# Gate and up products of a mixture of experts, computed by groups of 32 token rows on four column tiles of TensorE

## The chip, the cores and the metric

The kernel runs on one core of one Trainium2 chip, in one launch. The metric is the device time of that launch in microseconds (us). Three runs of the kernel before took 718.66, 719.11 and 720.58 us; the median is 719.11 us. The engines are named as the profile names them: PE is TensorE's matrix multiplication, PEld its loading of stationary operands, DVE is VectorE, ACT is ScalarE, POOL is GpSimd and SP is SyncE.

## The reference

One layer of an encoder, applied to 256 prompt tokens and 512 sample tokens (768 rows of 1024 numbers). A recurrent group and a spatial gating group come first; the change lies in the mixture of experts behind them. Each token goes to 2 of 16 experts:

```
for e in range(N_EXPERTS):                      # 16
    hdn = silu(t @ w1[e]) * (t @ w3[e])         # gate 1024x512, up 1024x512
    out = out + gate[:, e:e + 1] * (hdn @ w2[e])    # down 512x1024
```

`gate` is zero for the experts that were not chosen, so only the rows of the tokens that chose an expert have to be computed. A normalisation, a gated product with per-layer inputs and a last normalisation follow. All numbers are fp32.

## The kernel before, in words

The kernel is written out engine by engine: each engine has its own program, and semaphores alone order the engines among each other. What stands earlier in an engine's program is done earlier, so a wait holds up all that stands behind it on that engine.

The experts are worked off in 16 **rounds**, one for each expert, `main_round(i, par)` with r = 2 i + par. The first two rounds are written out, the others run in a loop of two rounds. A round has room for CAP = 160 tokens. `table` holds the number of tokens of each expert (`count`), which each engine that needs it reads at run time. An expert with more than 160 tokens would get a further round at the end.

**Inputs.** POOL gathers the rows of the tokens (L688) as quarter rows of 256 numbers, in groups of 32 tokens, into `xq`; DVE turns them in 32x32 blocks (`turn_rows`, L1809, five instructions of 128x256) into `xT`, where the 1024 inputs lie on 128 partitions times 8 chunks k and the tokens along the row. SP loads the weights of gate, up and down into slots of `ring`, 2 MB each, two rounds ahead: gate and up of a slot when PE has finished the gate and up products that used it (`gu_full`), down when the down products are finished (`yhi_full`, `thi_full`).

**Gate and up on PE.** `hidden` (L1035): for each of the four chunks f of 128 hidden units, 8 matmuls for gate and 8 for up, with a 128x128 block of weights stationary and n token columns streamed; n is 128, or 160 where `count` is over 128 (`by_size`). Hidden units come out on partitions, tokens along the row. An fp32 matmul shows in the trace as two records, so 64 matmuls are 128 records.

**Between.** In two halves of two chunks f: ACT applies silu to gate (`silu_half`, L1358), DVE multiplies by up (`hid_half`, L1871, and L1872 for the 32 columns over 128), ACT rounds the product to the reduced fp32r format (`hid_high_half`, L1364 and L1366), DVE computes the remainder (L1874, L1876). Each of these steps waits for the one before it on the other engine.

**Down on PE.** `down` (L1044 to L1046): hidden activations stationary, down weights streamed, three fp32r products for each chunk (high by high, high by low, low by high), 24 matmuls of 512 columns into banks 6 and 7. The order is half 0 into both banks, then half 1 into both banks. Where `count` is over 128, `further_down` (L1053, L1056) does the 32 rows above 128. For the products, ACT has to round the down weights (`down_high`, L1373, eight instructions) and DVE has to compute their remainders (`split_down`, L1883, eight instructions).

**Output.** `y_out`: ACT and DVE copy the result out of the banks (L1380, L1389 on ACT, L1889 to L1896 on DVE) and ACT issues the store to `y_scratch`: 96 rows where `count` is at most FEW = 96, else 128, and the rows over 128 apart.

The order in a round is, on PE: gate and up, down, further down. On ACT: down_high, silu and rounding of half 0, the same of half 1, y_out. On DVE: split_down, hid_half 0, turn_rows for the next round, hid_half 1, y_out (in the rounds with par = 0 as well as par = 1). The lines of the change are L208 (`silu`), L550 to L554 (`load_weights`), L1029 to L1107 (PE), L1354 to L1367 (ACT), L1813 (four memsets on DVE, once, ahead of round 0) and L1867 to L1877 (DVE).

## Time and profile before

| what | value |
|---|---|
| median of three runs | 719.11 us |
| the profiled execution's own time | 718.94 us |
| its span (first to last instruction) | 717.2 us |
| PE busy | 688.1 us, 96% of the span |
| DVE, ACT, POOL busy | 460.5, 301.6, 172.3 us |
| gate and up products (L1035), share of the chain that ended last | 32% |
| down products (L1044, L1045, L1046), share of it | 4% + 4% + 4% |
| mean transfer rate over the span | 237 GB/s |

The profile shows one execution. Its span leaves 1.7 us of the execution's time outside. The rounds of the experts fill the stretch from 277 to 623 us after the span's start. A busy PE is a PE with a matmul in flight; it is not by that at its peak. The granted clock is the share of the full TensorE clock that the chip gave in a stretch: 1.00 is 2.4 GHz and 0.50 is 1.2 GHz; its mean over the span is 0.991.

### The profile page before, as it was taken

The numbers are of one execution on the slowest core, as the hardware profiler recorded it, in microseconds if no ns is written. First come the engines' busy times: TensorE is split into PE (matmuls) and PEld (weight loads), VectorE is DVE, ScalarE is ACT, GpSimd is POOL, SyncE is SP. The second block draws the span as 40 slices with busy tenths as digits, with TensorE's granted clock in tenths as the row PEclk, the third lists the DMA queues.
The fourth block names the chain that finished last, engine by engine and source line by source line (L and its number), as shares of the span: only waits on it lengthen the run. The fifth ranks groups of instructions, "written<-read, shape, count | busy, mean of one in ns | idle before, by whom it ended". The sixth has DMA issues, their size and how long they took to land.

```text
span 717.2 us, 11839 instructions
## 1 busy us (share of the span) xinstructions
PE 688.1 (96%) x4352; PEld 594.0 (83%) x4353; DVE 460.5 (64%) x835; ACT 301.6 (42%) x550; POOL 172.3 (24%) x218
## 2 busy tenths in 40 slices
PE   6999999999999987999999999999999999989996
PEld 4987777688788856899998988999999999758885
DVE  5863998795654578655653553666665656687664
ACT  6608768672502232423441331334334333284243
POOL 4475110042001006221122202221122220046320
PEclk9999999999999998999999999999999999999999
DMA  9927974402215174978998686789999999363302
GB/s 319 302 59 248 273 193 162 177 0 104 103 57 237 59 294 155 401 295 326 380 353 315 218 371 251 284 337 353 373 392 364 345 315 386 138 206 118 118 29 89
DMA packets 51106, 170.32 MB, mean 237 GB/s; under 512 B 8585, under 2 KB 20393, under 8 KB 46970
## 3 DMA queue, kind: packets, MB, share of 16 engines
q1 hardware_dynamic: 42096, 143.10, 54.0%
q0 software_dynamic: 5424, 14.77, 6.5%
q10 hardware_dynamic: 3546, 11.91, 4.2%
q8 instruction: 26, 0.43, 0.2%
q14 instruction: 14, 0.11, 0.0%
HBM read 144.14 MB, written 24.05 MB: 234 GB/s over the span
## 4 chain that ended last, share of the span: by engine, by line
PE 87%; DVE 6%; ACT 3%; issue 1%; DMA 1%; POOL 0%; ACTq 0%; POOLq 0%; DVEq 0%
PE bank L797 35%; PE bank L1035 32%; PE bank L1044 4%; PE bank L1045 4%; PE bank L1046 4%; PE bank L777 2%; PE bank L845 1%; PE bank L1056 1%; PE bank L1053 1%; PE bank L785 1%; DMA regT<-y_scratch,slots 1%; DVE regX_r L1643 1%; ACT regR L1198 1%; PE bank L769 1%; PE bank L969 0%
## 5 line engine op out<-in xcount | busy, mean ns | idle before, releaser
L797 PE MATMUL bank<-ring_r,regT_r 128*128 128x512 f32 (+1 forms) x648 | 161.5, 384 | 1.6 <-ACT regR L1198 1.6
L797 PEld LDWEIGHTS bank<-ring_r,regT_r 128*128 128x128 f32 x648 | 117.5, 188 | 25.9 <-issue 3.4
L688 POOL DMA_INDIRECT regT<-n_scratch,idsi x80 | 75.1, 938 | 238.2 <-DVE regT L1809 106.5
L1035 PEld LDWEIGHTS bank<-regT,ring 128*128 128x128 f32 x1024 | 123.6, 194 | 2.7 <-issue 2.1
L1035 PE MATMUL bank<-regT,ring 128*128 128x128 f32 (+1 forms) x1024 | 123.9, 284 | 1.9 <-issue 1.9
L1035 PEld LDWEIGHTS bank<-regN,ring 128*128 128x128 f32 x1024 | 121.7, 191 | 0.7
L1035 PE MATMUL bank<-regN,ring 128*128 128x128 f32 (+1 forms) x1024 | 121.8, 281 | 0.0
L797 PE MATMUL bank<-regT_r,ring_r 128*128 128x256 f32 (+1 forms) x256 | 65.0, 343 | 2.1 <-POOL ring_r L653 2.1
L641 POOL TENSOR_SCALAR small<-small 128x1 f32<-128x1 f32 (+1 forms) x26 | 10.0, 384 | 181.7 <-ACT regN L1194 97.4
L797 PEld LDWEIGHTS bank<-regT_r,ring_r 128*128 128x128 f32 x256 | 45.3, 195 | 7.5 <-DVE h_r L1527 2.2
L1045 PE MATMUL bank<-ring_r,regR_r 128*128 128x512 f32 x128 | 49.9, 390 | 0.0
L1358 ACT ACTIVATE regR<-bank 128x320 f32<-128x320 f32 x32 | 13.8, 431 | 78.9 <-PE bank L1035 78.9
L1194 ACT ACTIVATE regN<-h 128x1024 f32<-128x1024 f32 x23 | 24.3, 1059 | 52.4 <-DVE h L1656 32.1
L797 PE MATMUL bank<-h_r,ring_r 128*128 128x512 f32 (+1 forms) x128 | 43.7, 342 | 0.0
L1883 DVE TENSOR_TENSOR ring_r<-ring,wsT_r 128x512 fp32r<-128x512 f32 x32 | 20.7, 689 | 29.1 <-ACT wsT_r L1373 29.1
L797 PE MATMUL bank<-ring_r,h_r 128*128 128x512 f32 x96 | 37.4, 389 | 0.0
L1380 ACT ACTIVATE regN<-bank 128x512 f32<-128x512 f32 x16 | 9.6, 598 | 63.5 <-PE bank L1046 63.5
L1871 DVE TENSOR_TENSOR regR<-regR,bank 128x256 f32<-128x256 f32 x32 | 13.4, 420 | 34.8 <-ACT regR L1358 34.4
L1373 ACT ACTIVATE wsT_r<-ring 128x512 fp32r<-128x512 f32 x32 | 18.4, 622 | 37.1 <-issue 22.5
L1889 DVE COPY regN<-bank 128x512 f32<-128x512 f32 x16 | 11.1, 692 | 34.6 <-PE bank L1046 34.6
L797 PE MATMUL bank<-ring_r 128*128 128x512 f32 x96 | 30.4, 398 | 1.2 <-DVE regX_r L1643 1.2
L470 POOL TENSOR_TENSOR ring_r<-ring,ring_r 128x1024 fp32r<-128x1024 f32 x12 | 28.9, 2446 | 6.9 <-ACT ring_r L462 6.9
(331 smaller groups left out, 1189.1 us busy)
## 6 DMA issues: line engine op xcount, KB each, us to landing
ring<-in_w_exp_down SPq DMA_DIRECT2D x16, 2048.0 KB, 14.6
ring<-in_w_exp_gate SPq DMA_DIRECT2D x16, 2048.0 KB, 8.4
ring<-in_w_exp_up SPq DMA_DIRECT2D x16, 2048.0 KB, 14.3
ring<-in_w_in SPq DMA_DIRECT2D x3, 2048.0 KB, 12.0
y_scratch<-zeros SPq DMA_DIRECT2D x4, 1408.0 KB, 12.6
y_scratch<-regN ACTq DMA_DIRECT2D x11, 384.0 KB
h<-in_x_sample SPq DMA_DIRECT2D x8, 512.0 KB, 9.7
y_scratch<-zeros SPq DMA_DIRECT2D x4, 1024.0 KB, 10.7
```

Of the source, the lines that this page charges most:

```text
L470: engine.tensor_tensor(ringR[:, lo, c], ring[:, lo, c], ringR[:, hi, c].bitcast(F32), ALU.subtract).then_inc(lo_ready[unit], 1)
L688: nc.gpsimd.indirect_dma_start(moe["xq", par][0:n, a, :], None, quarters, bass.IndirectOffsetOnAxis(ap=ids[0:n, :], axis=0)).then_inc(gath ...
L777: q = nc.tensor.transpose(ps(name)[:src.shape[1], at:at + n], src, ident[0:n, 0:n])
L797: q = nc.tensor.matmul(out, a[i], b[j], start=(k == n == 0), stop=(k == len(terms) - 1 and n == 2))
L1035: q = nc.tensor.matmul(bank[b][:, col:col + n], slot3(s)[:, k, f * P:(f + 1) * P], moe["xT", par][:, k, 0:n], start=(k == 0), stop=(k == K ...
L1044: nc.tensor.matmul(out[:, :], x_high, high, start=(f == 0), stop=False)
L1045: nc.tensor.matmul(out[:, :], x_high, low, start=False, stop=False)
L1046: q = nc.tensor.matmul(out[:, :], x_low, high, start=False, stop=(f == F4 - 1))
L1194: nc.scalar.activation(ntok[:, i, :], h[:, i, :], ACT.Square, accum_out=dst).then_inc(done, 1)
L1358: nc.scalar.activation(silu[:, 2 * half:2 * half + 2, :], bank[2 * half][:, :].rearrange("p (f s) -> p f s", f=2)[:, :, 0:CAP], ACT.Silu). ...
L1373: nc.scalar.activation(down_hi[f][j], down_part(par, f, j), ACT.Copy).then_inc(down_high_done, 1)
L1883: V.tensor_tensor(down_low(par, f, j), down_part(par, f, j), down_hi[f][j].bitcast(F32), ALU.subtract).then_inc(down_low_done, 1)
```

## The change

The roles of the operands of gate and up are exchanged. The tokens of a round are cut into **groups** of 32, and a group's 32 token columns of `xT` become the stationary operand (`group`, new L1051). The weights are streamed: 256 columns for each matmul, 128 of gate and the same 128 of up, which lie in neighbouring slots. The array is divided into four column tiles of 32 columns (`tile_position=(0, lo)`); tile f computes the hidden units f*128 to f*128+127. A group is 8 chunks k times 4 tiles, 32 matmuls. Tokens now come out on partitions (32 for each tile) and hidden units along the row.

Groups 0, 1 and 2 are always computed, group 3 only where `count` is over 96, group 4 only where it is over 128. The order on PE is 0, 1, 3, 2, 4. Where a group is left out, PE raises its semaphore at once (`fourth_full`, `fifth_full`), and the other engines work on what lies in the bank.

Between gate/up and down there are now four **units**: groups 0 and 1 together, group 3, group 2, group 4. For each, ACT applies silu (`silu_unit`, new L1369), DVE multiplies by up in place (new L1879) and turns the result in 32x32 blocks, one instruction for each group (`turn_unit`, new L1883), so that hidden units lie on partitions again; then ACT rounds (`high_unit`, new L1374) and DVE computes the remainder (`low_unit`, new L1889). DVE does all four units in one stretch, ahead of `turn_rows`.

The turned hidden units lie on partition p and chunk c as unit 4p + c, so the down weights are loaded in that order: 16 KB in one piece for each partition in place of four pieces of 4 KB.

Down waits for the first three units together and then does all 12 matmuls into bank 6 and all 12 into bank 7. The gate and up slots are free for the next load when `gu_full`, `fourth_full` and `fifth_full` are all there. The four memsets of banks 0 to 3 (L1814) go.

On PE, in a round of the loop, the end of gate and up and the start of down before (bank numbers as the program has them; regT_53 is `xT`, ring_49 the weights, regR_r_58 the hidden activations):

```order
L1065 COMPARE_AND_BRANCH [waits hid_done]
L1035 MATMUL bank2<-regT_53,ring_49 128x128 x8
L1035 MATMUL bank3<-regT_53,ring_49 128x128 x8
L1035 MATMUL bank2<-regT_53,ring_49 128x128 x8
L1035 MATMUL bank3<-regT_53,ring_49 128x128 x8
L1065 UNCONDITIONAL_BRANCH
...
L1044 MATMUL bank6<-wsT_r_62,regR_r_58 128x512 [waits hid_done]
L1045 MATMUL bank6<-ring_r_50,regR_r_58 128x512
```

and the same place on PE in the changed kernel, from the start of the round's gate and up to the start of its down:

```order
L1051 MATMUL bank0<-ring_49,regT_53 32x256 [waits ring_in2,ring_in1]
L1051 MATMUL bank0<-ring_49,regT_53 32x256 x63
L1089 COMPARE_AND_BRANCH
L1089 UNCONDITIONAL_BRANCH
L1051 MATMUL bank2<-ring_49,regT_53 32x256 x32
L1091 UNCONDITIONAL_BRANCH
L1051 MATMUL bank1<-ring_49,regT_53 32x256 x32
L1094 COMPARE_AND_BRANCH
...
L1061 MATMUL bank6<-wsT_r_62,regR_r_58 128x512 [waits hid_done]
```

The wait for the previous use of a bank ahead of each half of gate and up is gone; the wait for the hidden activations ahead of down stands behind three or more groups, and there is no second one in the middle of down.

On DVE, in a round of the loop, between split_down and y_out before (regR holds silu and hid, regT is `xq` and `xT`):

```order
L1868 ISA
L1871 TENSOR_TENSOR regR<-regR,bank 128x256 [waits silu_done]
L1872 TENSOR_TENSOR regR<-regR,bank 128x2x32
L1874 TENSOR_TENSOR regR_r<-regR,regR_r 128x256 [waits hid_high]
L1876 TENSOR_TENSOR regR_r<-regR,regR_r 128x2x32 [waits more_high]
L1809 STREAM_TRANSPOSE regT<-regT 128x8x32 [waits gathered0]
L1809 STREAM_TRANSPOSE regT<-regT 128x8x32 x4
L1868 REGISTER_ALU
L1871 TENSOR_TENSOR regR<-regR,bank 128x256 [waits silu_done]
L1872 TENSOR_TENSOR regR<-regR,bank 128x2x32
L1874 TENSOR_TENSOR regR_r<-regR,regR_r 128x256 [waits hid_high]
L1876 TENSOR_TENSOR regR_r<-regR,regR_r 128x2x32 [waits more_high]
```

and the same place on DVE in the changed kernel, up to the third unit:

```order
L1879 TENSOR_TENSOR regR<-regR,bank 128x256 [waits silu_done]
L1883 STREAM_TRANSPOSE regR<-regR 128x4x32 [waits hid_raw]
L1883 STREAM_TRANSPOSE regR<-regR 128x4x32
L1878 REGISTER_ALU
L1879 TENSOR_TENSOR regR<-regR,bank 128x128 [waits silu_done]
L1883 STREAM_TRANSPOSE regR<-regR 128x4x32 [waits hid_raw]
L1889 TENSOR_TENSOR regR_r<-regR,regR_r 128x4x64 [waits hid_high]
L1889 TENSOR_TENSOR regR_r<-regR,regR_r 128x4x32 [waits hid_high]
L1878 REGISTER_ALU
L1879 TENSOR_TENSOR regR<-regR,bank 128x128 [waits silu_done]
L1883 STREAM_TRANSPOSE regR<-regR 128x4x32 [waits hid_raw]
L1889 TENSOR_TENSOR regR_r<-regR,regR_r 128x4x32 [waits hid_high]
```

`turn_rows` has moved behind all units, and each unit has its transposes between the product and the remainder.

The diff, cut to its core:

```diff
-        silu = regR[:, 0:F4 * CAP].rearrange("p (f s) -> p f s", f=F4)
+        silu = regR[:, 0:QG * P].rearrange("p (a j) -> p a j", a=QG)
...
+        UNITS = ((0, 2), (3, 1), (2, 1), (4, 1))
+        def groups_psum(a, n):
+            b = bank[max(a - 1, 0)]
+            at = 2 * P if a == 1 else 0
+            return b[:, at:at + 2 * P * n].rearrange("p (a g j) -> p a g j", a=n, g=2)
+        def hidden_of(u):
+            a, n = UNITS[u]
+            if a == 4:
+                return more_hid, more_hi, more_lo
+            return tuple(x[:, :, a * QROWS:(a + n) * QROWS] for x in (hid, hid_hi, hid_lo))
...
-                if src is w_exp_down:
-                    sp.dma_start(ring[:, s, :].rearrange("p (k n) -> p k n", k=F4), w.rearrange("(k p) n -> p k n", p=P)).then_inc(ring_in[s], 16)
-                else:
-                    sp.dma_start(slot3(s), w.rearrange("(p k) n -> p k n", p=P)).then_inc(ring_in[s], 16)
+                dst = ring[:, s, :].rearrange("p (k n) -> p k n", k=F4) if src is w_exp_down else slot3(s)
+                sp.dma_start(dst, w.rearrange("(p k) n -> p k n", p=P)).then_inc(ring_in[s], 16)
...
-                    gu, down = [(gu_full, 2 * done)], [(yhi_full, done), (thi_full, done)]
+                    gu, down = [(gu_full, 2 * done), (fourth_full, done), (fifth_full, done)], [(yhi_full, done), (thi_full, done)]
...
-            def hidden(f, par, n):
-                sg, su, _ = moe_slots(par)
-                half, col = f // 2, (f % 2) * 256
-                for b, s in ((2 * half, sg), (2 * half + 1, su)):
-                    for k in range(KD):
-                        q = nc.tensor.matmul(bank[b][:, col:col + n], slot3(s)[:, k, f * P:(f + 1) * P], moe["xT", par][:, k, 0:n],
-                                             start=(k == 0), stop=(k == KD - 1))
+            def group(a, par):
+                sg = moe_slots(par)[0]
+                out = groups_psum(a, 1)[:, 0]
+                for k in range(KD):
+                    for f in range(F4):
+                        lo = QROWS * f
+                        q = nc.tensor.matmul(out[lo:lo + QROWS], moe["xT", par][:, k, a * QROWS:(a + 1) * QROWS],
+                                             ring[:, sg:sg + 2, k * DE + f * P:k * DE + (f + 1) * P],
+                                             start=(k == 0), stop=(k == KD - 1), tile_position=(0, lo))
                 return q
-            def down(out, par, j, chunks):
-                for f in chunks:
+            def down(out, par, j):
...
-                for half in range(2):
+                group(0, par)
+                group(1, par).then_inc(gu_full, 1)
+                with pe.If(count < FEW + 1):
+                    pe.sem_inc(fourth_full, 1)
+                with pe.Else():
+                    group(3, par).then_inc(fourth_full, 1)
+                group(2, par).then_inc(gu_full, 1)
+                with pe.If(count < P + 1):
+                    pe.sem_inc(fifth_full, 1)
+                with pe.Else():
                     if prev_hidden is not None:
-                        pe.wait_ge(hid_done, 2 * prev_hidden + half + 1)
-                    def body(n, half=half):
-                        hidden(2 * half, par, n)
-                        hidden(2 * half + 1, par, n).then_inc(gu_full, 1)
-                    by_size(count, body)
+                        pe.wait_ge(hid_done, 4 * r)
+                    group(4, par).then_inc(fifth_full, 1)
                 pe.wait_ge(down_low_done, 8 * (r + 1))
                 if prev_hidden is not None:
                     pe.wait_ge(ylo_drained, 2 * r)
                     pe.wait_ge(yhi_drained, 2 * r)
                     pe.wait_ge(y2_summed, r)
-                for half in range(2):
-                    pe.wait_ge(hid_done, 2 * r + half + 1)
-                    for j in range(2):
-                        q = down(bank[6 + j], par, j, (2 * half, 2 * half + 1))
-                        if half == 1:
-                            q.then_inc((ylo_full, yhi_full)[j], 1)
+                pe.wait_ge(hid_done, 4 * r + 3)
+                down(bank[6], par, 0).then_inc(ylo_full, 1)
+                down(bank[7], par, 1).then_inc(yhi_full, 1)
                 with pe.If(count < P + 1):
                     pe.sem_inc(tlo_full, 1)
                     pe.sem_inc(thi_full, 1)
                 with pe.Else():
-                    pe.wait_ge(more_done, 2 * r + 2)
+                    pe.wait_ge(hid_done, 4 * r + 4)
                     further_down(bank[4], par, 0).then_inc(tlo_full, 1)
...
-            pe.wait_ge(banks_cleared, 5)
+            pe.wait_ge(banks_cleared, 1)
...
+            def silu_unit(r, u, first):
+                landed, value = ((gu_full, 2 * r + 1), (fourth_full, r + 1), (gu_full, 2 * r + 2), (fifth_full, r + 1))[u]
+                a, n = UNITS[u]
+                act.wait_ge(landed, value)
                 if not first:
-                    act.wait_ge(hid_done, 2 * r - 1 + half)
-                nc.scalar.activation(silu[:, 2 * half:2 * half + 2, :],
-                                     bank[2 * half][:, :].rearrange("p (f s) -> p f s", f=2)[:, :, 0:CAP], ACT.Silu).then_inc(silu_done, 1)
-            def hid_high_half(r, half):
-                two = slice(2 * half, 2 * half + 2)
-                act.wait_ge(hid_raw, 2 * r + half + 1)
-                nc.scalar.activation(hid_hi[:, two, :], hid[:, two, :], ACT.Copy).then_inc(hid_high, 1)
-                act.wait_ge(more_raw, 2 * r + half + 1)
-                nc.scalar.activation(more_hi[:, two, :], more_hid[:, two, :], ACT.Copy).then_inc(more_high, 1)
+                    act.wait_ge(hid_turned, 4 * r - 3 + u)
+                nc.scalar.activation(silu[:, a:a + n, :], groups_psum(a, n)[:, :, 0, :], ACT.Silu).then_inc(silu_done, 1)
+            def high_unit(r, u):
+                raw, high, _ = hidden_of(u)
+                act.wait_ge(hid_turned, 4 * r + u + 1)
+                nc.scalar.activation(high, raw, ACT.Copy).then_inc(hid_high, 1)
+            def take_hidden(r, first):
+                silu_unit(r, 0, first)
+                silu_unit(r, 1, first)
+                high_unit(r, 0)
+                high_unit(r, 1)
+                for u in (2, 3):
+                    silu_unit(r, u, first)
+                    high_unit(r, u)
...
-            for b in range(4):
-                V.memset(bank[b][:, :].rearrange("p (f s) -> p f s", f=2)[:, :, CLASSES[0]:CAP], 0.0).then_inc(banks_cleared, 1)
...
+            def turn_unit(r, u):
+                a, n = UNITS[u]
+                dve.wait_ge(silu_done, 4 * r + u + 1)
+                V.tensor_tensor(silu[:, a:a + n, :], silu[:, a:a + n, :], groups_psum(a, n)[:, :, 1, :], ALU.mult).then_inc(hid_raw, 1)
+                dve.wait_ge(hid_raw, 4 * r + u + 1)
+                raw = hidden_of(u)[0]
+                for at in range(n):
+                    q = V.transpose(raw[:, :, at * QROWS:(at + 1) * QROWS], silu[:, a + at, :].rearrange("p (j c) -> p c j", c=F4))
+                q.then_inc(hid_turned, 1)
+            def low_unit(r, u):
+                raw, high, low = hidden_of(u)
+                dve.wait_ge(hid_high, 4 * r + u + 1)
+                V.tensor_tensor(low, raw, high.bitcast(F32), ALU.subtract).then_inc(hid_done, 1)
+            def make_hidden(r):
+                turn_unit(r, 0)
+                turn_unit(r, 1)
+                low_unit(r, 0)
+                low_unit(r, 1)
+                for u in (2, 3):
+                    turn_unit(r, u)
+                    low_unit(r, u)
...
-                hid_half(r, 0)
+                make_hidden(r)
                 turn_rows(1 - par, 16 * QG * (i + 1))
-                hid_half(r, 1)
```

## Rows read from the trace of the kernel before

**Rows 1.** The page's parts 1 (busy us, share, instructions) and 4 (the chain by engine).
```profile
PE 688.1 (96%) x4352; PEld 594.0 (83%) x4353; DVE 460.5 (64%) x835; ACT 301.6 (42%) x550; POOL 172.3 (24%) x218
...
PE 87%; DVE 6%; ACT 3%; issue 1%; DMA 1%; POOL 0%; ACTq 0%; POOLq 0%; DVEq 0%
```

**Rows 2.** PE's instructions by time: start, us, line, tiles, shape, count, [idle before].
```profile
296.81 0.50 PE L1044 MATMUL bank<-regX_r,regR_r 128*128 128x512 f32 x1 [0.49 <-DVE regR_r L1874]
...
299.71 17.55 PE L1035 MATMUL bank<-regN,ring 128*128 128x160 f32 x128
316.99 0.50 PE L1044 MATMUL bank<-wsT_r,regR_r 128*128 128x512 f32 x1
...
445.23 14.45 PE L1035 MATMUL bank<-regN,ring 128*128 128x128 f32 x128
...
484.75 14.45 PE L1035 MATMUL bank<-regN,ring 128*128 128x128 f32 x128
498.96 0.48 PE L1044 MATMUL bank<-wsT_r,regR_r 128*128 128x512 f32 x1
```

**Rows 3.** Groups of instructions by form: one of the two xT buffers.
```profile
L1035 PE MATMUL bank<-regT,ring 128*128 128x128 f32 x768 | 88.8, 279 | 1.9 <-issue 1.9
L1035 PE MATMUL bank<-regT,ring 128*128 128x160 f32 x256 | 35.1, 299 | 0.0
```

**Rows 4.** The page's part 6, DMA issues: stores of 96 rows.
```profile
y_scratch<-regN ACTq DMA_DIRECT2D x11, 384.0 KB
```

**Rows 5.** Stretches of time: length, busy us (instructions) by engine, granted clock, DMA share, GB/s.
```profile
12.45:14.50 2.05, 0.00 (x1) 0.03 (x1) 1.91 (x3) 2.05 (x3) 1.90 (x1) 1.00 1.03 410
15.00:18.30 3.30, 3.30 (x17) 3.24 (x16) 3.23 (x7) 3.30 (x6) 1.37 (x2) 0.50 1.26 218
270.82:277.00 6.18, 2.14 (x16) 1.93 (x17) 5.26 (x33) 3.55 (x7) 2.31 (x3) 0.79 0.29 109
274.40:281.20 6.80, 4.87 (x25) 4.74 (x25) 5.95 (x31) 2.32 (x5) 5.28 (x6) 0.50 0.31 93
277.00:293.31 16.31, 16.31 (x129) 16.31 (x129) 13.76 (x46) 6.67 (x14) 7.18 (x8) 0.87 0.76 267
484.75:504.50 19.75, 19.75 (x154) 18.80 (x153) 12.54 (x26) 7.34 (x16) 4.93 (x6) 1.00 0.91 358
625.00:639.00 14.00, 11.81 (x34) 5.48 (x34) 8.71 (x12) 8.96 (x17) 6.62 (x6) 1.00 0.56 180
```

**Rows 6.** PE's matmuls on column tiles, by time.
```profile
81.16 0.38 PE L845 MATMUL bank<-regX,ring 64*64 64x256 f32 x2
81.37 0.38 PE L845 MATMUL bank<-regX,ring 64*64 64x256 f32 x2
...
226.34 0.64 PE L933 MATMUL bank<-regR,wr 128*32 128x128 f32 x16
```

**Rows 7.** DVE by time, in the round that starts at 484.75.
```profile
494.54 0.42 DVE L1871 TENSOR_TENSOR regR<-regR,bank 128x256 f32<-128x256 f32 x1
494.87 0.22 DVE L1872 TENSOR_TENSOR regR<-regR,bank 128x64 f32<-128x64 f32 x1
...
495.92 2.75 DVE L1809 STREAM_TRANSPOSE regT<-regT 128x256 f32<-128x256 f32 x5
```

**Rows 8.** DVE's first product by up in rounds 0, 7 and 10, by time.
```profile
291.25 0.42 DVE L1871 TENSOR_TENSOR regR<-regR,bank 128x256 f32<-128x256 f32 x1 [0.41 <-ACT regR L1358]
...
453.26 0.42 DVE L1871 TENSOR_TENSOR regR<-regR,bank 128x256 f32<-128x256 f32 x1
...
514.55 0.42 DVE L1871 TENSOR_TENSOR regR<-regR,bank 128x256 f32<-128x256 f32 x1
```

**Rows 9.** ACT by time, in the round that starts at 484.75.
```profile
493.11 0.42 ACT L1358 ACTIVATE regR<-bank 128x320 f32<-128x320 f32 x1
494.99 0.42 ACT L1364 ACTIVATE regR_r<-regR 128x256 fp32r<-128x256 f32 x1 [1.46 <-DVE regR L1871]
495.31 0.24 ACT L1366 ACTIVATE regR_r<-regR 128x64 fp32r<-128x64 f32 x1
```

More of the change, by code:

```diff
@@ L54 @@
 NSLOT = NROUND * CAP
-CLASSES = (128, 160)
 NYG = 4
@@ L275, in hybrid_encoder_kernel @@
         t_full, t_drained = sem("t_full"), sem("t_drained")
-        gu_full, silu_done, hid_done = sem("gu_full"), sem("silu_done"), sem("hid_done")
-        hid_raw, hid_high = sem("hid_raw"), sem("hid_high")
-        more_raw, more_high, more_done = sem("more_raw"), sem("more_high"), sem("more_done")
+        gu_full, fourth_full, fifth_full = sem("gu_full"), sem("fourth_full"), sem("fifth_full")
+        silu_done, hid_raw, hid_turned, hid_high, hid_done = (sem(x) for x in ("silu_done", "hid_raw", "hid_turned", "hid_high", "hid_done"))
         y2_part, y2_summed = sem("y2_part"), sem("y2_summed")
@@ L579, in _ @@
                     e = sp.value_load(table[0:1, bass.ds(j + T_EXP, 1)], min_val=0, max_val=NE - 1)
-                    gu, down = [(gu_full, 2 * (NE + j))], [(yhi_full, NE + j), (thi_full, NE + j)]
+                    gu, down = [(gu_full, 2 * (NE + j)), (fourth_full, NE + j), (fifth_full, NE + j)], [(yhi_full, NE + j), (thi_full, NE + j)]
                     load_expert(0, e, (gu, gu, down))
@@ L1027, in first_turn @@
                 q.then_inc(t_full, 1)
-            def hidden(f, par, n):
-                sg, su, _ = moe_slots(par)
-                half, col = f // 2, (f % 2) * 256
-                for b, s in ((2 * half, sg), (2 * half + 1, su)):
-                    for k in range(KD):
-                        q = nc.tensor.matmul(bank[b][:, col:col + n], slot3(s)[:, k, f * P:(f + 1) * P], moe["xT", par][:, k, 0:n],
-                                             start=(k == 0), stop=(k == KD - 1))
-                return q
-            def down(out, par, j, chunks):
-                for f in chunks:
+            def group(a, par):
[7 more added lines that the diff above has]
+                                             start=(k == 0), stop=(k == KD - 1), tile_position=(0, lo))
+                return q
+            def down(out, par, j):
+                for f in range(F4):
                     high, low = down_hi[f][j], down_low(par, f, j)
@@ L1144, in _ @@
                     over_round(j)
+            pe.wait_ge(hid_done, 4 * (NE + more))
             pe.wait_ge(ring_in[3], 16 * (1 + NE // 2 + more + 1))
@@ L1401, in main_round @@
                 down_high(par, 16 * (before[moe_slots(par)[2]] + 1 + i))
-                silu_half(r, 0, first)
-                hid_high_half(r, 0)
-                silu_half(r, 1, first)
-                hid_high_half(r, 1)
+                take_hidden(r, first)
                 y_out(r, par, first, None if isinstance(i, int) else 32 * i)
@@ L1863, in _ @@
             dve.sem_inc(slots_ready, 1)
-            def hid_half(r, half):
-                dve.wait_ge(silu_done, 2 * r + half + 1)
-                two = slice(2 * half, 2 * half + 2)
-                up = bank[2 * half + 1][:, :].rearrange("p (f s) -> p f s", f=2)
-                V.tensor_tensor(hid[:, two, :], silu[:, two, 0:P], up[:, :, 0:P], ALU.mult).then_inc(hid_raw, 1)
-                V.tensor_tensor(more_hid[:, two, :], silu[:, two, P:CAP], up[:, :, P:CAP], ALU.mult).then_inc(more_raw, 1)
-                dve.wait_ge(hid_high, 2 * r + half + 1)
-                V.tensor_tensor(hid_lo[:, two, :], hid[:, two, :], hid_hi[:, two, :].bitcast(F32), ALU.subtract).then_inc(hid_done, 1)
-                dve.wait_ge(more_high, 2 * r + half + 1)
-                V.tensor_tensor(more_lo[:, two, :], more_hid[:, two, :], more_hi[:, two, :].bitcast(F32), ALU.subtract).then_inc(more_done, 1)
+            def turn_unit(r, u):
[19 more added lines that the diff above has]
+                    low_unit(r, u)
             def split_down(r, par):
```

21 lines of the change are left out of this document (4 added, 17 removed).

## The prediction

> **What bounds the kernel now.** First the busy times and the chain of waits [rows 1]: PE is busy 688.1 of 717.2 us and makes 87% of the chain that ended last. So a round is as long as PE's work in it, unless PE waits. Then PE's instructions by time [rows 2]. A round with 128 token columns starts at 484.75 and goes over to down at 498.96: 14.21 us for 128 records, 0.111 us each. With 160 columns it is 316.99 - 299.71 = 17.28 us. The round that starts at 484.75 takes 19.75 us [rows 5], so down takes 5.54 us. No idle stands ahead of down there: each half's way through ACT and DVE lies beside the other half's matmuls. Only round 0 has a stop in down, 0.49 us at 296.81. Then the counts: on each of the two xT buffers 768 records have 128 columns and 256 have 160 [rows 3], so 12 rounds are of the first kind and 4 of the second. Eleven rounds store 96 rows [rows 4]. So 11 rounds are short (up to 96 tokens), one has 97 to 128 and four are long.
>
> **PE's part of the change.** A group is 32 matmuls of two records, 64 records on four tiles, so 16 sets of four. The trace has tiles at work together: the gate products of the recurrent group, 64x64 with 256 columns, start one set of four at 81.16 and the next at 81.37, 0.21 us later [rows 6]. One full-array record of 256 columns would take as much: 32 more columns cost (17.28 - 14.21)/128 = 0.024 us, which gives 0.135 + 3 x 0.024 = 0.21 us. The router's 128x32 tiles put 16 records of 128 columns into 0.64 us, where 16 x 0.111 = 1.78 us would be needed in line. I take 0.215 us for a set and 3.44 us for a group: 10.3 us for three groups, 13.8 for four, 17.2 for five. On PE alone a short round gains 3.9 us, the one of 97 to 128 gains 0.4 and a long one 0.1.
>
> The Trainium skill speaks against the full factor: its page "TensorE: Matmul & The Clock Gate", section "Measured speedup vs the span model", gives 2.38 times for three column tiles; by that ratio a group would take 4.3 us. The rows above show four tiles at the time of one, not that ratio.
>
> **The way from the last group to down.** Here the gain goes. Down now waits for units 0, 1 and 2, and DVE cannot start unit 0 before split_down is done. It is free at 494.54, which is 9.79 us after the round's start, and at 514.55 in round 10, which starts at 504.50: 10.05 us [rows 5, 7, 8]. After a long round it is 453.26 - 445.23 = 8.0 us [rows 2, 8]. That time hangs on the output of the round before and on ACT's down_high, which the change leaves where they are.
>
> Prices from that point: DVE product 256 wide 0.42 us; 64 wide 0.22, so 128 wide 0.28; a hop between engines 0.03 (494.54 + 0.42 to 494.99) [rows 7, 9]. ACT takes 0.42 for 256 and 0.24 for 64 columns, so 0.30 for 128 [rows 9]. Five transposes of 256 columns take 2.75 us [rows 7], some 0.6 us each with a start every 0.53. No row has 128 columns: 0.30 us if the time goes by columns, 0.60 if it does not. I take 0.37, with a start every 0.30, since product and activation both keep two thirds of their time at half the width, and the lower end is the nearer one.
>
> The Trainium skill, page "VectorE: DVE Perf Modes", section "The three transpose paths", has 311 ns for a 128x128 transpose on VectorE (bf16); by that the sum below would be 0.2 us less in a round.
>
> Unit 0: 0.42 + 0.03, two transposes 0.30 + 0.30; unit 1: 0.28 + 0.03 + 0.37: 1.73 us. Then both remainders, with ACT's rounding of unit 1 between: 0.57. Then unit 2: product 0.28, hop, transpose 0.37, hop, rounding 0.30, hop, remainder 0.28, start of PE 0.05: 1.37 with the hops. Together 3.68 us. Unit 2 cannot start before its group is done either: end of the matmuls, 0.27 until the last one lands, 0.33 for silu.
>
> **The sum with the clock held.** Eight short rounds follow a round without further down. Down starts at 9.92 + 3.68 = 13.6 us in place of 14.21: -0.61 each, -4.9. Rounds 2 and 7 follow a long one; there the group decides: 10.3 + 0.6 + 1.37 = 12.3, -1.9 each, -3.8. Round 0: DVE starts the product at 291.25, 14.25 us in [rows 5, 8]; the four memsets that go give 0.3 back, 3.68 more is 17.6, against 16.31 plus some 0.8 lost in down: +0.5. The round of 97 to 128: 13.8 + 0.6 + 1.37 = 15.7, +1.5. Long rounds: units 0 to 2 are done during group 4, -0.1 each, -0.3. Sum -7.0 us: 11 rounds whose PE work shrank by 3.9 us give back less than a fifth of it.
>
> **What the new stop does to the clock.** In the eight rounds PE now stands still from about 10.5 to 13.6 us, 3.1 us each; in round 0 some 5 us; in three more 1.8. The trace shows what such stops do [rows 5]. After 2.05 us without a matmul (12.45 to 14.50) the granted clock fell to 0.50, the 1.2 GHz level, for the stretch 15.0 to 18.3. In the stretch 270.82 to 277.00, with 4.0 of 6.2 us idle, it fell too, and stayed at 0.50 from 274.4 to 281.2. The 2.2 us of idle in 625 to 639 did not lower it. A stop of 3.1 us is longer than any of these, so I expect the fall after most of them. Its price: 3.3 us at half the clock lose 1.65 us; round 0 with the longer fall took 16.31 against 14.21, 2.1 us. The least is 0, if the half-rate stretch fell wholly into the stop. I take 1.5, near the first, since a part may lie in the stop. Down is the first thing behind the stop, and nothing covers it. With eight falls (round 0 and seven of the eight) that is +12.0.
>
> Forecast: -7.0 + 12.0 = +5.0, 723.9 us against the profiled execution's 718.94 (span 717.2 and 1.7 around it). The median of the runs lies 0.2 above that: 724.
>
> **Costed at nothing.** Down weights in 16 KB pieces and earlier gate and up loads: transfers took 0.91 of a 19.75 us round [rows 5], 18.0 us, and rounds stay at 19.1 or above save rounds 2 and 7, which follow long ones; below 18.0 the loads would set the pace. turn_rows, behind all units, ends some 17.6 us into a round instead of 13.9, still 1.5 us before the next round's matmuls; past that, PE would wait for x_turned, and POOL's gathers behind it start later, with a round of slack. Unit 3 on old data costs DVE 1.2 us behind unit 2, beside down. DVE's copy of bank 6 stands behind these too, but the bank fills 2.7 us before down ends.
>
> **Rivals.** (a) The clock holds; this ends on the other side. The place is the stop ahead of down, the price -7.0: 712 us. For it: one stop of 2.2 us left the clock alone, and a round is otherwise dense matmul work, while the stretch at 270 had transposes. Against: two stops of about 2 us lowered it. It decides at 7.0/1.5, fewer than five falls. Three to five falls give 716.5 to 719.5. (b) The tiles do not keep step over 64 records: with sets a quarter slower, 4.3 us for a group, the short rounds start down at 14.9 (8 x 1.3), rounds 2 and 7 lose 2.6, the one of 97 to 128 3.4 and the long ones 4.3 each, +36 in sum; with half of the falls some 754 us. For it: rows 6 shows only short bursts. Against: they run at the full factor. (c) A transpose of 128 columns costs as much as one of 256: +0.9 us in twelve rounds, 735 us. For it: a fixed share can't be excluded; against: the even start every 0.53 us.
>
> **How the numbers follow.** Forecast 0.50, with a range of its own from 720 to 729 (six to nine falls of 1.3 to 1.7, the way 0.3 shorter or longer); clock holds 0.28; three to five falls 0.12; (b) 0.04; (c) 0.06. A change under 0.3% (2.2 us) can't be told from none here. Slower than 721.3: nine tenths of the forecast, (b) and (c), 0.56. Within: the rest of the forecast and most of the few falls, 0.15. Faster than 716.9: mostly (a), 0.29. The range runs from 711, (a) with the way a little shorter, to 732, short of (b) and the worst of (c).
>
> **What the profile after would show.** L1051 at 3.4 us for a group. A gap on PE ahead of new L1061 of about 3 us, ended by DVE's L1889, in the short rounds. Granted clock 0.50 over the start of down and a mean well below 0.99. Down at about 7 us where the clock fell and 5.5 where it did not. The prediction is wrong if the mean clock stays at 0.99, if the gap is under 2 us, or if a set of four records takes more than 0.25 us.

## The result, and the profile after

The changed kernel took 733.46 us (median of four runs, 731.33 to 734.22) against 718.88 for the kernel before on the same chip: a ratio of 1.0193, with a 95% interval from 1.0165 to 1.0221. It is slower, as forecast, but by 14.6 us and not by 5; the time lies 1.5 us outside the range.

The page of the changed kernel, parts 1 and 4, answers to [rows 1]:

```profile
PE 667.3 (91%) x5952; PEld 480.3 (66%) x5953; DVE 492.1 (67%) x911; ACT 306.3 (42%) x582; POOL 171.0 (23%) x218
...
PE 72%; DVE 11%; ACT 9%; issue 5%; ACTq 2%; POOL 0%; DMA 0%; POOLq 0%; DVEq 0%
```

PE works 21 us less, and the kernel takes longer: DVE, ACT and issue now hold 25% of the chain that ended last, where they held 10%. The whole stretch of the 16 rounds, before and then after (length, busy us of PE, PEld, DVE, ACT, POOL, granted clock, DMA share, GB/s):

```profile
277.00:623.13 346.13, 345.64 (x2496) 322.74 (x2496) 205.08 (x431) 118.47 (x257) 72.75 (x78) 0.99 0.84 326
```
```profile
277.40:637.14 359.74, 324.50 (x4096) 208.85 (x4096) 237.89 (x512) 124.18 (x290) 73.07 (x78) 0.94 0.81 313
```

The rounds take 13.6 us more, and the stretch behind them 94 us in both. Before, PE idled 0.5 us in them; now 35 us, at a mean clock of 0.94. Two rounds side by side, PE by time, answer to [rows 2]:

```profile
450.90 10.57 PE L1051 MATMUL bank<-ring,regN 128*32 128x256 f32 x192
463.37 0.50 PE L1061 MATMUL bank<-wsT_r,regR_r 128*128 128x512 f32 x1 [1.90 <-DVE regR_r L1889]
...
469.03 10.57 PE L1051 MATMUL bank<-ring,regT 128*32 128x256 f32 x192
...
482.66 0.60 PE L1061 MATMUL bank<-wsT_r,regR_r 128*128 128x512 f32 x1 [3.06 <-DVE regR_r L1889]
```

Round 7, behind a long round, stands still for 1.90 us ahead of down, round 8 for 3.06, both until DVE's last remainder. What that does to down is in the stretches, which answer to [rows 5]:

```profile
463.37:469.03 5.66, 5.66 (x24) 4.42 (x24) 5.21 (x11) 0.31 (x1) 1.04 (x2) 1.00 0.90 379
469.03:482.66 13.63, 10.57 (x194) 6.14 (x193) 9.07 (x21) 7.25 (x17) 3.62 (x4) 1.00 0.97 382
482.66:489.94 7.28, 7.28 (x24) 5.57 (x25) 5.47 (x11) 0.31 (x1) 2.47 (x3) 0.77 1.00 428
```

Down of round 7 takes 5.66 us at a clock of 1.00. Down of round 8 takes 7.28 us at a mean of 0.77, the 1.2 GHz level over its first part. Down takes 5.66 to 5.67 us in rounds 7 and 13, which keep the clock behind stops of 1.90; in ten rounds it took 7.05 us or more: rounds 0, 2, 3, 8 to 12, 14 and 15, all behind stops of 2.7 to 3.8 us. Above 5.66, the ten cost 16.7 us: nine at 1.5 each, and round 12, with 8.59, 2.9. Which rounds fall is not fixed: in the run with unused code (below), where PE does the same work, rounds 0, 2, 3 and 8 to 15 fell, round 13 behind 1.90 us among them, and round 12 paid 1.4.

The way through DVE in round 9 answers to [rows 7]:

```profile
499.62 0.42 DVE L1879 TENSOR_TENSOR regR<-regR,bank 128x256 f32<-128x256 f32 x1
500.08 0.71 DVE L1883 STREAM_TRANSPOSE regR<-regR 128x128 f32<-128x128 f32 x2
500.71 0.24 DVE L1879 TENSOR_TENSOR regR<-regR,bank 128x128 f32<-128x128 f32 x1
500.99 0.40 DVE L1883 STREAM_TRANSPOSE regR<-regR 128x128 f32<-128x128 f32 x1
501.31 0.75 DVE L1889 TENSOR_TENSOR regR_r<-regR,regR_r 128x256 fp32r<-128x256 f32 x2
501.98 0.28 DVE L1879 TENSOR_TENSOR regR<-regR,bank 128x128 f32<-128x128 f32 x1
502.29 0.40 DVE L1883 STREAM_TRANSPOSE regR<-regR 128x128 f32<-128x128 f32 x1
503.07 0.29 DVE L1889 TENSOR_TENSOR regR_r<-regR,regR_r 128x128 fp32r<-128x128 f32 x1 [0.38 <-ACT regR_r L1374]
```

From 499.62 to down's start at 503.42 it is 3.80 us; 3.68 were forecast. What holds DVE up ahead of it stands on ACT: DVE's split_down (L1905) waits for ACT's rounding of the down weights. First that group from the page (busy us, mean ns | idle before, releaser), then ACT in round 10 (start, us, instruction, idle before):

```profile
L1905 DVE TENSOR_TENSOR ring_r<-ring,wsT_r 128x512 fp32r<-128x512 f32 x32 | 20.7, 689 | 28.6 <-ACT wsT_r L1390 28.6
```

```profile
510.76 0.60 ACT L1397 ACTIVATE regN<-bank 128x512 f32<-128x512 f32 x1 [6.42 <-PE bank L1063]
511.68 0.33 ACTq L1402 DMA_DIRECT2D y_scratch<-regN  x1
512.21 0.59 ACT L1406 ACTIVATE regN<-bank 32x512 f32<-32x512 f32 x1 [0.85 <-ACT regN L1397]
513.90 0.49 ACTq L1412 DMA_DIRECT2D y_scratch<-regN  x1
514.89 1.15 ACT L1390 ACTIVATE wsT_r<-ring 128x512 fp32r<-128x512 f32 x2 [2.09 <-issue]
```

From the end of the copy of bank 7 to the first rounding of the down weights 3.5 us pass, in which ACT sends two stores, copies 32 rows and waits for DVE. split_down and the units queue behind that. The wait of split_down is no new one (29.1 us in sum before, 28.6 now); what is new is that PE has no work left beside it.

### The profile page after: what moved, and what is told of

It is laid out like the page before. It is cut to its first block, busy times and chain, and to the rows that moved or that the text cites. A ratio compares the mean times of both kernels' runs of the same rounds, so it can differ in the third digit from the quotient of the medians.

```text
span 731.1 us, 15297 instructions
## 1 busy us (share of the span) xinstructions
PE 667.3 (91%) x5952; PEld 480.3 (66%) x5953; DVE 492.1 (67%) x911; ACT 306.3 (42%) x582; POOL 171.0 (23%) x218
## 4 chain that ended last, share of the span: by engine, by line
PE 72%; DVE 11%; ACT 9%; issue 5%; ACTq 2%; POOL 0%; DMA 0%; POOLq 0%; DVEq 0%
PE bank L810 35%; PE bank L1051 14%; PE bank L1061 5%; PE bank L1062 5%; PE bank L1063 5%; PE bank L790 2%; ACT regX_r L1390 2%; DVE regR L1883 2%; PE bank L858 1%; DVE regR L1879 1%; ACT wsT_r L1390 1%; PE bank L1073 1%; PE bank L1070 1%; ACT regR_r L1374 1%; PE bank L798 1%
## 5 line engine op out<-in xcount | busy, mean ns | idle before, releaser
L1051 PE MATMUL bank<-ring,regT 128*32 128x256 f32 x1792 | 101.0, 385 | 2.0 <-issue 1.1
L1051 PE MATMUL bank<-ring,regN 128*32 128x256 f32 x1856 | 101.8, 379 | 0.0
L1051 PEld LDWEIGHTS bank<-ring,regT 128*32 128x32 f32 x1792 | 58.7, 111 | 43.1 <-issue 6.0
L1051 PEld LDWEIGHTS bank<-ring,regN 128*32 128x32 f32 x1856 | 59.5, 110 | 41.4 <-issue 3.0
L1062 PE MATMUL bank<-ring_r,regR_r 128*128 128x512 f32 x128 | 56.3, 440 | 0.0
L1061 PE MATMUL bank<-wsT_r,regR_r 128*128 128x512 f32 x32 | 16.8, 526 | 34.2 <-DVE regR_r L1889 34.2
L1374 ACT ACTIVATE regR_r<-regR 128x256 fp32r<-128x256 f32 (+1 forms) x64 | 21.5, 336 | 51.5 <-DVE regR L1883 51.4
L1905 DVE TENSOR_TENSOR ring_r<-ring,wsT_r 128x512 fp32r<-128x512 f32 x32 | 20.7, 689 | 28.6 <-ACT wsT_r L1390 28.6
L1879 DVE TENSOR_TENSOR regR<-regR,bank 128x256 f32<-128x256 f32 (+1 forms) x64 | 19.9, 312 | 24.1 <-ACT regR L1369 23.6
L1918 DVE TENSOR_TENSOR regN<-bank,regN 32x512 f32<-32x512 f32 x16 | 10.9, 682 | 36.4 <-ACT regN L1406 36.4
L1061 PEld LDWEIGHTS bank<-wsT_r,regR_r 128*128 128x128 f32 x32 | 6.9, 214 | 42.3 <-DVE regR_r L1889 35.7
```

What stands on the lines that cost most here:

```text
L1051: q = nc.tensor.matmul(out[lo:lo + QROWS], moe["xT", par][:, k, a * QROWS:(a + 1) * QROWS], ring[:, sg:sg + 2, k * DE + f * P:k * DE + (f ...
L1061: nc.tensor.matmul(out[:, :], x_high, high, start=(f == 0), stop=False)
L1062: nc.tensor.matmul(out[:, :], x_high, low, start=False, stop=False)
L1374: nc.scalar.activation(high, raw, ACT.Copy).then_inc(hid_high, 1)
L1879: V.tensor_tensor(silu[:, a:a + n, :], silu[:, a:a + n, :], groups_psum(a, n)[:, :, 1, :], ALU.mult).then_inc(hid_raw, 1)
L1905: V.tensor_tensor(down_low(par, f, j), down_part(par, f, j), down_hi[f][j].bitcast(F32), ALU.subtract).then_inc(down_low_done, 1)
```

## The experiments

The theory: (A) the stop ahead of down lowers the clock there. The rivals: (B) down is slower for another reason: the switch from column tiles to the whole array, weights in 16 KB pieces, or the transfers beside it; and, later, (C) any work added to PE costs elsewhere. The baseline of each ratio is the kernel before.

**A stop without column tiles.** The kernel before, with its wait moved ahead of down:

```
+                pe.wait_ge(hid_done, 2 * r + 2)
                 for half in range(2):
                     pe.wait_ge(hid_done, 2 * r + half + 1)
```

> The kernel before the change, all on 128 columns and with no column tiles in its gate and up products, with one wait moved: down waits for both halves of the hidden at its start, not for the second half in its middle. PE then stands still ahead of down for the second half's way through ACT and DVE, about 2.0 to 2.3 us in each of 16 rounds: 32 to 37 us. If a stop alone lowers the granted clock: falls to 0.50 behind part of the stops (stops of 1.90 us showed both outcomes, stops of 2.9 all fell), 5 to 14 of them at 1.6 us, mean clock 0.97 to 0.98, 760 to 778 us. If the falls come with the column tiles: clock 0.99, one fall, down at 5.5 us throughout, 751 to 756.

Measured: 777.78 us, ratio 1.0816 (1.0798 to 1.0834), mean clock 0.968. The stop ahead of down in round 9, then down in rounds 9 and 3, in stretches:

```profile
532.24 0.77 PE L1044 MATMUL bank<-wsT_r,regR_r 128*128 128x512 f32 x1 [1.97 <-DVE regR_r L1875]
```
```profile
532.24:539.42 7.18, 7.18 (x24) 5.82 (x25) 1.16 (x3) 0.00 (x0) 2.74 (x3) 0.76 0.92 387
373.62:379.19 5.57, 5.57 (x25) 4.61 (x26) 1.17 (x3) 0.00 (x0) 2.84 (x4) 1.00 0.91 379
```

The same down, with neither groups nor the new layout of its weights, at the same transfers (0.92 and 0.91): about 7.2 us at 0.76 in 12 rounds, and 5.6 to 5.7 at 1.00 in four. Down starts later by 36 us in sum (2.2 us in most rounds), and the falls add 12 x 1.6 = 19, together 55 of the 56.4 us by which the span grew. So neither tiles nor layout nor transfers are needed for a fall; a stop alone brings one.

**Filling the stop with a group.** PE computes 6, 3 or 8 of the 8 k steps of group 4 in rounds of up to 128 tokens (shortened; the group's wait for the round before moves ahead of both branches):

```
                 with pe.If(count < P + 1):
-                    pe.sem_inc(fifth_full, 1)
+                    group(4, par, 6).then_inc(fifth_full, 1)
```

> The changed kernel, with one addition: in rounds of up to 128 tokens PE computes six of the eight k steps of group 4 right behind group 2 (96 sets of records, 2.58 us at 0.215 us a set); their result is never stored. Nothing else changes, so the way through ACT and DVE is as long as before and down starts no later. Theory A (the stop ahead of down is what lowers the granted clock in down): the stop shrinks from 2.9-3.06 us to 0.3-0.5 us, the 10 falls to 0.50 in the rounds go, down takes 5.6 us in every round, and the time falls by about 17 us, to 716 (714 to 718), which is faster than the kernel before the change by 2 to 4 us. Theory B (down is slower for another reason: the switch from column tiles to the whole array, its weights in 16 KB pieces, or transfers beside it): down stays at 7.1 us or more, and the time stays at 733 or rises by the added work.

Measured: 773.62 us, ratio 1.0744 (1.0719 to 1.0770). Neither theory had this. Down did go back to 5.66 us (round 8, the first row), but PE now idles elsewhere. Then follow the chain of waits at the head of a pass of the loop (start, us, what), the group of L1051 on one xT buffer from the page (busy us, mean ns | idle before, releaser), and PE's instruction queue in the stretch 370 to 675 (packets, MB, share):

```profile
506.82:512.48 5.66, 5.66 (x28) 4.43 (x24) 4.80 (x10) 0.59 (x2) 0.77 (x1) 1.00 0.81 281
```
```profile
484.59 0.23 PE bank L1062
485.04 5.53 issue
490.57 8.90 PE bank L1051 x128
499.47 1.17 issue
```
```profile
L1051 PE MATMUL bank<-ring,regT 128*32 128x256 f32 x2080 | 130.3, 412 | 42.3 <-issue 41.0
```
```profile
q8 instruction: 52, 0.85, 1.2%
```

At the head of five of the loop's seven passes PE stands for over 5 us with no releaser (3.2 us at a sixth), and the queue brings 52 pieces of code in that stretch. In the changed kernel the same queue brings six in the loop's first pass, 329 to 370, and none between 370 and 625: the code came once and stayed.

```profile
q8 instruction: 6, 0.10, 0.9%
```

> As the other addition, but with three of the eight k steps of group 4 (1.29 us) behind group 2; the result is never stored. The stop ahead of down shrinks from 2.9-3.06 us to 1.6-1.8 us, and in the rounds where it was 1.9 us to 0.6. Theory A with the stop's length as what decides: after stops of 1.90 us the changed kernel showed no fall, so none is left but round 0's at most (3.8 us there become 2.5): 717 us (715 to 719). If any stop of more than half a microsecond ahead of down lowers the clock: 732. Theory B (down slow for another reason): 733.

Measured: 724.78 us, ratio 1.0078 (1.0049 to 1.0107), 8.7 us less than the changed kernel and 7.8 more than expected. Seven stops of 1.65 to 1.83 us are left in rounds 8 to 12, 14 and 15; down takes 5.7 us in all seven, and the trace shows no refetching (29 pieces of code in all). Round 8:

```profile
484.19 0.50 PE L1061 MATMUL bank<-wsT_r,regR_r 128*128 128x512 f32 x1 [1.83 <-DVE regR_r L1889]
```
```profile
484.19:489.85 5.66, 5.66 (x24) 4.42 (x25) 5.21 (x11) 0.31 (x1) 1.05 (x2) 1.00 0.92 382
```

Most of the missing part lies in the loop's first pass, where round 3 shows a stop of 2.88 us put down to issue, with a fall behind it, and in the tail, the stretch behind the rounds, which has a fall at 641 and is 1.9 us longer.

> As the other additions, but with all of group 4 (3.44 us) behind group 2 in rounds of up to 128 tokens; the result is never stored. The stop is more than filled: PE reaches down 0.4-0.5 us later than ACT and DVE need in eight rounds, and 1.5 us later in three. Theory A: no fall, down at 5.6 us, and 8 x 0.5 + 3 x 1.5 = 8 us above the addition of six steps: 724 us (721 to 727), so filling the stop with more than it holds costs what it adds, but still less than the falls. Theory B: 733 + 8 = 741.

Measured: 798.33 us (786.90 to 802.17 in four runs); 84 pieces of code in all, as with six steps. The same failure, so the run tells nothing on the stop.

**Code that never runs.** A branch that no count reaches holds the six k steps:

```
+                    with pe.If(count < NTOK + 1):
                         group(4, par).then_inc(fifth_full, 1)
+                    with pe.Else():
+                        group(4, par, 6).then_inc(fifth_full, 1)
```

> The changed kernel with code that never runs: in each round a branch that no token count reaches holds the 24 matmuls of six k steps. PE does exactly the work of the changed kernel. If the length of the loop's code is what cost 40 us in the addition of six steps (fetched anew in each pass, whether it runs or not): 84 instruction pieces, PE idle several us at the head of each pass, 760 to 775 us. If only code that runs counts: 28 to 32 pieces and 733 us, and the extra time of that addition was the work itself.

Measured: 733.36 us in a single run, and 28 pieces of code, as in the changed kernel. The length of the loop as written costs nothing here; the pieces are fetched anew when the added code runs. Why the limit lies between three and six k steps, these runs do not show. The Trainium skill, page "Runtime: NRT & Kernel Launch", section "Instruction fetch mechanics", says that code comes in 16 KiB pieces, one after another, into a memory of 128 KiB on TensorE, and that a taken branch to code outside the two pieces at hand stalls the engine until it is fetched. The stalls agree with it; that only two are at hand does not, since the changed kernel's loop brought six pieces in its first pass (96 KiB) and then ran from 370 to 625, back to its start in each pass, without a fetch.

**Filling it with few instructions.** Eight full-array products of down weights, into bank 4, whose content is not needed in such a round:

```
+                with pe.If(count < P + 1):
+                    for n in range(8):
+                        nc.tensor.matmul(bank[4][:, :], down_hi[0][0][:, 0:P], down_hi[n % F4][1], start=(n == 0), stop=(n == 7))
                 pe.wait_ge(hid_done, 4 * r + 3)
```

> The stop filled in another way, with a sixth of the instructions: in rounds of up to 128 tokens PE does eight full-array products of down weights already in SBUF (128x128 by 128x512, 0.23 us each at full clock, 1.84 us) into bank 4 ahead of its wait for the hidden; nothing of them is stored, and no load waits for them. Theory A (the stop lowers the clock, and the two additions of group 4 were slow only because PE's loop grew: its instruction queue fetched 84 pieces of 16 KB there against 28, nine in each pass of the loop, with PE idle 5.5 us at the head of a pass): stops of 1.1 us, at most two falls (round 0 and one other), instruction pieces at 28 to 30, 717 us (715 to 720). Theory C (any added work of PE in the stop, or more heat of the array, costs elsewhere): 725 or more. Theory B (down is slow for a reason other than the stop): 733.

Measured: 720.66 us, ratio 1.0025 (1.0014 to 1.0035): 12.8 us less than the changed kernel by adding work to it, which is against C. The mean clock is 0.989 again; the stop that is left and down in round 8:

```profile
480.60 0.50 PE L1061 MATMUL bank<-wsT_r,regR_r 128*128 128x512 f32 x1 [1.03 <-DVE regR_r L1892]
```
```profile
480.60:486.26 5.66, 5.66 (x25) 4.42 (x25) 5.21 (x11) 0.31 (x1) 1.05 (x2) 1.00 1.03 440
```

Here the transfers take 1.03, the most of all the downs shown, behind the same groups and with the same layout of the weights, and down keeps 5.66 us. So none of what B names is enough for a fall, as none was needed for one with the moved wait: B is out, and A is shown from both sides. Most of the 4 us that lack to the expectation are again round 2 in the first pass (down 15.2 us into it instead of 13.3, and at 6.3 us partly slow) and the tail (1.4 us longer, with a fall).

**The way ahead of down.** The order on ACT and DVE in a round, by the names of its steps, same work:

```
 ACT  y_high(r - 1); down_high(r); y2_high(r - 1); take_hidden(r); y_store(r - 1)
 DVE  y_low(r - 1); split_down(r); y2_sum(r - 1); make_hidden(r); turn_rows
```

> The changed kernel with another order on ACT and DVE, and the same work: ACT rounds the down weights of a round right behind its copy of bank 7, and its two stores of the round before go out behind that round's last rounding of hidden; DVE's remainders of the down weights go ahead of its last add on the round before. In the changed kernel 3.5 us pass on ACT from the end of that copy (511.36) to the first rounding (514.89). Theory A (the way from the last output over the down weights to unit 0 sets down's start, and the stop lowers the clock): split_down ends about 3 us earlier, then group 2 decides: down starts some 12.3 us into a short round instead of 13.5, the stop is 1.9 us as in the two rounds where the clock held, and most falls go: 733 - 8 x 1.2 - 15 = 708 us (703 to 714). If the stop shrinks but the clock falls in as many rounds: 723. If down's start hangs on something else (loads, the groups): 730 to 733. A round cannot get much below 18.0 us, which its transfers take.

Measured: 721.49 us, ratio 1.0031 (1.0010 to 1.0053). ACT's rounding of the down weights now follows the copy of bank 7 at once, and DVE's first unit waits for silu, not for the split:

```profile
465.17 0.60 ACT L1401 ACTIVATE regN<-bank 128x512 f32<-128x512 f32 x1 [4.93 <-PE bank L1068]
465.67 1.14 ACT L1395 ACTIVATE wsT_r<-ring 128x512 fp32r<-128x512 f32 x2
...
472.66 0.42 DVE L1898 TENSOR_TENSOR regR<-regR,bank 128x256 f32<-128x256 f32 x1 [0.84 <-ACT regR L1374]
```

Down starts at 12.47 us in each of rounds 7 to 12, 14 and 15: the forecast's price for "there the group decides" (12.3). But the stop that is left, 1.90 us, still lowers the clock in five rounds of nine. Two downs behind equal stops:

```profile
459.31:464.98 5.67, 5.67 (x25) 4.43 (x25) 5.22 (x11) 0.31 (x1) 1.05 (x2) 1.00 0.90 379
477.45:484.76 7.31, 7.31 (x25) 5.56 (x25) 5.47 (x11) 0.31 (x1) 2.50 (x3) 0.77 0.93 365
```

So the expected 708 was wrong where it took two rounds at 1.90 us for a rule. It also had no price for the tail, which is 97.5 us long against 94.0, with a fall in it.

**Both together,** the later stores and five full-array products:

> The other order on ACT and DVE (stores behind hidden, rounding of the down weights right behind the copy of bank 7) and five full-array products (1.15 us) in the stop that is left, 1.90 us, both together. With that order alone seven of its stops of 1.90 to 3.8 us still lowered the clock in the profiled execution, at some 1.6 us each. Theory A: stops of 0.75 us, no fall but round 0's perhaps, 721.5 - 7 x 1.6 = 710 us (707 to 713), faster than the kernel before by more than 1%. If the loads are the bound now (short rounds of 18.1 us, transfers at 0.94 to 0.97): 715 to 718, with PE waiting at the head of rounds instead. If the stop isn't the cause: 722.

Measured: 715.37 us, ratio 0.9930 (0.9910 to 0.9951): faster than the kernel before, less than expected. From round 7 on there are no falls, and a short round takes 18.14 us where it took 19.75 [rows 5]; the stretch of round 8, and the first gather behind the rounds on POOL:

```profile
469.20:487.34 18.14, 17.59 (x223) 11.43 (x222) 14.34 (x31) 7.57 (x18) 4.75 (x6) 1.00 0.99 390
```
```profile
624.73 0.96 POOL L767 DMA_INDIRECT regT<-y_scratch,slots  x1 [38.63 <-DMA y_scratch<-regN]
```

What lacks lies in rounds 0, 2 and 3, where falls remain, and behind the rounds: the gather that reads the stored rows starts 6.9 us behind down's end (617.84), where it was 5.7 in the changed kernel, a fall follows at 632.6, and the tail is 96.2 us long against 94.0.

**The last round's stores in their old order,** with five and with three products (shortened):

```
-                y_high(r, par, store_count)
-                y2_high(r, par)
-                y_store(r, par)
+                ...                    # y_out of the changed kernel, for the last round only
```

> The later stores with five full-array products, and one change more: behind the last round the two stores go out in the order of the changed kernel (the 96 or 128 rows as soon as their two copies are done, then the rest). With the later stores the stretch behind the last down took 96.3 us against 94.0 in the changed kernel: the gathers that read the stored rows began 6.9 us behind down's end against 5.7. Expected: 715.4 - 1.2 to 2.3 = 713.5 us (712 to 715). If the tail's extra time comes from something else (loads of the last weights): 715.4 as before.

Measured: 712.38 us, ratio 0.9893 (0.9875 to 0.9911).

> The same with three products (0.69 us) in place of five in the stop. Stops of 1.2 us remain ahead of down; stops of 1.65 and 1.83 us lowered nothing in the addition of three k steps, so the clock should hold in rounds 7 to 15. The two rounds of the loop's first pass, where down came 1.1 and 1.9 us later with five products than without them, lose less with fewer instructions: 713 us (711.5 to 714.5), the same as with five products or up to 1 us better. If stops of 1.2 us lowered the clock in some rounds: 716 or more.

Measured: 712.30 us, ratio 0.9914 (0.9894 to 0.9934), not to be told from five products. With three products the gather starts 5.6 us behind down's end (615.13), and the tail takes 93.5 us, without a fall; the stretch of round 8 and that gather:

```profile
466.43:484.56 18.13, 17.12 (x220) 11.06 (x219) 14.34 (x31) 7.57 (x18) 4.73 (x6) 1.00 0.98 388
```
```profile
620.68 0.96 POOL L767 DMA_INDIRECT regT<-y_scratch,slots  x1 [37.29 <-DMA y_scratch<-regN]
```

Both versions beat the kernel before by 0.9 to 1.1%. Transfers take 0.98 of a round, which suggests that PE's order has little more to give; no run tests that.

## Why the prediction came out short

**Right: the mechanism and the sign.** The gap on PE ahead of down is 2.9 to 3.1 us in the eight rounds (3.1 forecast), DVE's L1889 ends it, down starts 13.5 to 13.6 us into them (13.6 forecast), and down behind it takes some 7.2 us at a lowered clock (8.59 in round 12). Rival (a) fell with the mean clock of 0.968, rival (c) with a transpose of 128 columns that takes 0.40 us and starts every 0.31.

**Right: the group.** 192 records run from one start to the last end in 10.57 us (10.3 forecast), 320 in 17.47 (17.2), which is 3.45 us for each further group: rival (b) did not come. The Trainium skill's ratio of 2.38 for three column tiles, in "TensorE: Matmul & The Clock Gate", section "Measured speedup vs the span model", from which the prediction estimated 4.3 us for a group, is not borne out by these four-tile groups. The Trainium skill's 311 ns for a bf16 transpose, in "VectorE: DVE Perf Modes", section "The three transpose paths", is the spacing of these fp32 ones (0.71 us for two); one by itself takes 0.40. By that figure the prediction's sum would have come out 0.1 us lower in a round (0.37 less 0.31, twice), and not 0.2 as it says.

**The step that failed: "eight falls (round 0 and seven of the eight)" at 1.5, +12.0.** It was mis-sized: ten falls and 16.7 us. The price for one was right in nine of the ten (1.5). All of the eight rounds fell, and round 2 fell too, with a stop of 2.72 us where 1.8 was forecast; round 12 paid 2.9, which the run with unused code did not repeat. That is 4.7 of the 8.9 us between the forecast for the profiled execution (723.9) and its 732.8.

**The second step: the sum with the clock held, -7.0.** It was mis-sized too: 13.6 less 16.7 leaves -3.1 in the rounds, and another 0.4 lies ahead of them. Its terms:

- Eight short rounds: -0.66 each at down's start, near the -0.61 forecast, but down from its start to the next group takes 5.66 us, at full clock, where it took 5.54, which had no price: -4.3, not -4.9. Most of the 0.12 lies at the switch of forms: the next group starts 0.32 us behind the last product of down, and the next product stood 0.23 behind it before.
- Long rounds: "-0.1 each" was +0.25, since down starts 17.40 us into them where it was 17.28, and further down takes 3.76 to the next group where it took 3.67. That is 1.3 us in four rounds.
- "Rounds 2 and 7 down start at 12.3" held in round 7 (12.47), not in round 2 (13.28). In round 2 the last remainder is done at 341.69, and PE starts at 342.56:

```profile
341.40 0.29 DVE L1889 TENSOR_TENSOR regR_r<-regR,regR_r 128x128 fp32r<-128x128 f32 x1 [0.38 <-ACT regR_r L1374]
```
```profile
342.56 0.49 PE L1061 MATMUL bank<-wsT_r,regR_r 128*128 128x512 f32 x1 [2.72 <-DVE regR_r L1889]
```
```profile
q8 instruction: 1, 0.02, 2.7%
```

The third row is PE's instruction queue from 338.5 to 341: a piece of code comes in while PE has jumped over groups 3 and 4, in the loop's first pass. That PE waits for it fits the 0.87 us, and the refetching runs show that such waits exist; for this round it is argued, not shown by a run of its own.
- Round 0 came out at +1.0 instead of +0.5 and round 13 at +1.85 instead of +1.5. In round 0 PE also idles 1.05 us inside the groups, put down to issue, behind the jump over group 3.

So half of the miss is the number and size of the falls, and half is small costs of the new form that no row of before priced: switches between forms, and, as argued above, jumps over code that is not there yet.

## What to carry to other kernels

When a change takes work from TensorE and leaves the chain through the other engines where it is, the work turns into a stop, and the stop is paid for twice: as idle time, and at half the clock in a part of what follows. Shorten the chain first (here ACT's stores stood ahead of the weights that the next product needs), and cover the rest of the stop with products that nobody reads, in as few instructions as possible. Count the code that runs in a loop on PE before adding small tiles to it.

## What the runs showed of the hardware that was not expected

- Equal stops do not have equal ends. Of 27 stops of 1.90 to 1.97 us ahead of down (the changed kernel, the one with unused code, the later stores, the wait in the kernel before), 17 were followed by a down of 7 us or more. Of the stops of 2.7 to 3.8 us in the changed kernel all ten were; but one of 2.71 us in the kernel with the moved wait was not, nor one of 2.76 us in the last kernel with three products (both in round 0). None of the seven of 1.65 to 1.83 us with three k steps was.
- Code that runs in PE's loop has a limit between three and six k steps added to each of its two rounds: with six the queue fetched 52 pieces in the stretch 370 to 675, and PE stood still for 41.0 us ahead of the groups of one buffer with no releaser. The same code, never run, cost nothing.
- Work added to PE made the kernel 12.8 us faster, by holding the clock.
